# One identity pass for both heads in the levels of the RWKV solve

## The diff under test

One pass over both heads' banks stands in place of two passes. It waits for head 1's product, and counts both steps when it is done. The waits of TensorE and the pass ahead of the levels are as they were.

```diff
                     for l in range(1, LEVELS):
-                        for h in range(2):
-                            MP.wait(dve, i, f"y{h}{l}")
-                            plus_one(one_more[:, h], h)
-                            MV.done(dve, f"y{h}{l}")
+                        MP.wait(dve, i, f"y1{l}")
+                        step(dve.tensor_tensor(one_more, k.ps[:, 0:2, 0:TC * L].rearrange("p h (t n) -> p h t n", t=TC),
+                                               eye64.unsqueeze(1).unsqueeze(1).to_broadcast([P, 2, TC, L]), ALU.add))
+                        MV.done(dve, f"y0{l}")
+                        MV.done(dve, f"y1{l}")
                         if l == 3 and i:
                             tail(i - 1)
                         if ahead:
```

## The computation

```python
def _rwkv_step(state, inp):
    r_t, w_t, k_t, v_t, kk_t, a_t = inp
    sa = jnp.einsum("bhvk,bhk->bhv", state, -kk_t)
    state = (state * w_t[:, :, None, :] + sa[..., None] * (kk_t * a_t)[:, :, None, :]
             + v_t[..., None] * k_t[:, :, None, :])
    out = jnp.einsum("bhvk,bhk->bhv", state, r_t)
    return state, out

...
    _, out = lax.scan(_rwkv_step, s0, tuple(seq_first(t) for t in (r, decay, k, v, kk, a)))
```

## Baseline

| what | before |
|---|---|
| time, median of 3 runs | 4177.96 us (4177.8 to 4178.89) |
| the profiled execution's own time | 4177.56 us |
| its span | 4175.5 us |
| mean granted TensorE clock | 0.908 |
| TensorE busy, 1190 to 1230 us | 35.71 us of 40 |
| VectorE busy, 1190 to 1230 us | 25.09 us of 40 |
| granted clock, 1190 to 1230 us | 0.92 |
| granted clock, 1237 to 1257 us (levels of one pair) | 0.99 |

### Profiler output for the unedited kernel

One profiled execution on the slowest core, in us unless ns is written; L12 is line 12 of the kernel. 1 busy time (PEld: TensorE's weight loads), 2 busy tenths in 40 slices (PEclk: granted clock), 3 DMA queues, 4 the chain that ended last, 5 costly groups with the idle time before them and its releaser, 6 DMA issues. The chain is left out here.

```text
span 4175.5 us, 49364 instructions
## 1 busy us (share of the span) xinstructions
PE 3527.8 (84%) x20300; PEld 1868.6 (45%) x20300; DVE 1399.2 (34%) x2334; ACT 727.9 (17%) x1285; POOL 82.0 (2%) x68
## 2 busy tenths in 40 slices
PE   8998889979788888989678478999968847699996
PEld 3433554334377733434234344545433334455453
DVE  1112841221166514671355822101025483311011
ACT  0002430110233401000331120111124121111110
POOL 0000000000022100000000000000000000000000
PEclk9999889989899989999889588999988967799998
DMA  4221112120311034662102026999970210399996
GB/s 158 81 96 49 42 72 85 61 96 38 138 34 42 18 116 156 240 252 73 62 1 98 23 82 250 429 429 429 428 313 5 81 41 20 145 426 429 429 429 279
DMA packets 130035, 696.66 MB, mean 167 GB/s; under 512 B 13072, under 2 KB 18704, under 8 KB 99664
## 3 DMA queue, kind: packets, MB, share of 16 engines
q1 hardware_dynamic: 110176, 650.13, 38.7%
q10 hardware_dynamic: 17392, 35.85, 2.3%
q0 software_dynamic: 2304, 8.39, 0.6%
HBM read 652.91 MB, written 41.42 MB: 166 GB/s over the span
## 5 line engine op out<-in xcount | busy, mean ns | idle before, releaser
L190 PE MATMUL banks<-work_a,weight_ring 128*128 128x512 f32 x1280 | 569.5, 607 | 64.3 <-PEq L140 40.5
L190 PE MATMUL banks<-residual,weight_ring 128*128 128x512 f32 x1280 | 561.7, 601 | 44.2 <-PEq L140 44.2
L2658 PE MATMUL banks<-weight_ring,work_c 128*64 128x512 f32 x2240 | 493.4, 593 | 25.2 <-DMA weight_ring<-in_w 23.4
L190 PEld LDWEIGHTS banks<-work_a,weight_ring 128*128 128x128 f32 x1280 | 248.7, 195 | 384.5 <-issue 360.8
L190 PEld LDWEIGHTS banks<-residual,weight_ring 128*128 128x128 f32 x1280 | 245.7, 193 | 355.2 <-issue 355.2
L190 PE MATMUL banks<-work_b,weight_ring 128*128 128x512 f32 x768 | 334.3, 593 | 4.9 <-DVE work_b L412 2.9
L2658 PEld LDWEIGHTS banks<-weight_ring,work_c 128*64 128x64 f32 x2240 | 176.7, 137 | 333.9 <-issue 286.9
L2647 PE MATMUL banks<-tmp,work_b 128*128 128x128 f32 x2368 | 278.5, 279 | 34.4 <-DVEq L2740 34.4
L2647 PEld LDWEIGHTS banks<-tmp,work_b 128*128 128x128 f32 x2368 | 271.4, 194 | 63.1 <-DVEq L2740 34.7
L2748 DVE TENSOR_TENSOR tmp<-tmp,banks 128x512 f32<-128x512 f32 x35 | 37.9, 1082 | 725.0 <-PE banks L2658 725.0
L2673 PE MATMUL banks<-weight_ring,tmp 128*64 128x512 f32 x1120 | 248.0, 594 | 29.1 <-ACT tmp L2705 29.1
(11 more groups left out here) (547 smaller groups left out, 3673.8 us busy)
## 6 DMA issues: line engine op xcount, KB each, us to landing
weight_ring<-in_w SPq DMA_DIRECT2D x210, 2048.0 KB, 17.6
weight_ring<-in_conv_w_in SPq DMA_DIRECT2D x16, 2048.0 KB, 12.8
work_b<-in_w_ada_chunks SPq DMA_DIRECT2D x12, 2048.0 KB, 7.4
work_c<-in_w_ada_chunks SPq DMA_DIRECT2D x12, 2048.0 KB, 7.5
expert_rows<-work_c ACTq DMA_DIRECT2D x35, 512.0 KB, 10.5
weight_ring<-in_ple_gate SPq DMA_DIRECT2D x8, 2048.0 KB, 11.4
weight_ring<-in_rwkv_w_rkvz SPq DMA_DIRECT2D x8, 2048.0 KB, 9.1
rwkv_scratch<-tmp ACTq DMA_DIRECT2D x48, 256.0 KB, 2.0
```

Source lines behind the costliest of these rows:

```text
L190: last = pe.matmul(bank, w[:, c, m:m + size], src[:, c, :], start=(c == 0), stop=(c == kc - 1))
L2658: ins = pe.matmul(k.ps[side[h], 2 + j, :], xb[:, c, side[h]], slots[j][h][:, c, :], start=(c == 0), stop=(c == DC - 1))
```

## Timing with the edit

The kernel needs nearly the same time, 0.35% more.

The kernel after takes 4191.99 us (median of 10 runs, 4189.47 to 4196.37), the kernel before 4177.88 us beside it (median of 10, 4173.15 to 4183.43). The ratio is 1.0035 with a 95% interval of 1.0027 to 1.0044, so it is slower by 11.3 to 18.4 us (0.0027 and 0.0044 of 4177.88). The profiled executions took 4190.75 us after and 4177.56 us before.

A forecast was written before the change was run, and what follows sets the result against it. TensorE was taken to set the pace level by level, with VectorE's pass as link. Losses of 13.0 (levels 1, 3), 4.7 (level 5) and 1.6 us (unfilled places) sum to 19.3 us: 4197.5 us, between 4189 and 4208.

The forecast's parts named there:

- lost overlap: RWKV heads' solve: the joint pass must wait for head 1's y, so TensorE restarts later; 19.3 us in all.
- The gap in levels 1 and 3: Levels 1 and 3 of eight pairs: head 0's result ready 0.81 us later, 16 x 0.81 = 13.0 us lost.
- Level 5: Level 5 of eight pairs: y ends 0.34 us before TensorE's restart; joint pass loses 8 x 0.59 = 4.7 us.
- The places without a filling product: Level 2 of the first pair and level 4 of the last: no product fills the wait, 1.6 us lost.
- Levels 2 and 4 of the other pairs: TensorE has variance products or next pair's sums there, so the later joint pass costs nothing.
- What could have turned the sign: VectorE's backlog sets the pace, so 0.16 us in each of 40 levels comes back: 6 us, to 4172 us.
- The granted clock: TensorE's clock: if the extra gaps also lower it, the loss is more than 19.3 us; no size given.

## Afterwards

### Why the prediction was right, and by how much it was off

**What was forecast.** Slower, because VectorE's pass with the identity is a link in TensorE's chain, and a joint pass can't start until the `y` product of head 1 is done; 19.3 us, to 4197.5 us (4177.96 + 19.3 is 4197.3). Measured were 4191.99 us, 14.1 us more than the 4177.88 us of the kernel before in the same runs, with an interval of 11.3 to 18.4 us. **The main cause of the slowdown is this lost overlap.** In levels 1, 3 and 5 of all eight pairs of heads TensorE now stands still for 0.85 us between its `y` products and the next ones; before, the gap was 0.12 us in 17 of these 24 places. All gaps together grew by 16.0 us. With the joint pass in levels 1, 3 and 5 alone the kernel lost the same within the noise (4193.7 against 4176.46 us); with it in levels 2 and 4 alone it lost nothing that shows (4179.07 us).

**Which part of the lost overlap it is.** With two passes of the old length that both wait for head 1's product the gap was 0.58 to 0.59 us, and the kernel took 4182.55 us. So about two thirds of the 0.73 us more are the wait (0.47). The last third (0.26), by difference, is that the joint pass takes 0.692 us where head 0's alone took 0.424. The Trainium skill, in "VectorE: DVE Perf Modes", section on the TRN2 errata, gives an fp32 tensor_tensor add as (N + 151) / 0.96 ns; the estimates by it are 690.6 ns for 512 columns and 424 ns for 256. The trace agrees, with 692 and 424 ns, here with a source in PSUM.

**The gap in levels 1 and 3 was mis-sized.** The forecast was 0.81 us for each of 16 gaps, 13.0 us. They grew by 5.87 + 5.45 = 11.3 us. The step that was off took 0.12 us from the end of the `y` products to VectorE's start, like the hand-over from VectorE back to TensorE. It is 0.05 us in the trace of the new kernel (1252.92 to 1252.97 us in one level), so 0.85 - 0.12 = 0.73 us remain. And two of the eight gaps of level 3 had already been 0.28 and 0.39 us, as VectorE was late there.

**Level 5** was forecast to lose 8 x 0.59 = 4.7 us, and lost 4.38. The gap of before was taken as 0.34 us in all pairs; it was 0.12 in three, 0.34 in four and 0.70 in one, 0.30 on average, which adds 0.3 us to the loss. The smaller hand-over takes 0.6 us off.

**The places without a filling product were wrong.** In levels 2 and 4 TensorE has products for another pair between `y` and the products that wait for the pass, but not in level 2 of the first pair and level 4 of the last. These two were forecast to lose 1.6 us together, from a gap of 0.12 us. They lost 0.27. The kernel before already stood still there: level 2 of the first pair,

```profile
1158.38 1.10 PE L1273 MATMUL banks<-weight_ring 64*64 64x64 f32 x32
...
1159.17 0.48 DVE L1501 TENSOR_SCALAR work_c<-weight_ring,pair_params 128x512 f32<-128x512 f32 x1
...
1159.80 1.00 DVE L1556 TENSOR_TENSOR work_c<-banks,head_consts 128x256 f32<-128x256 f32 x2
...
1160.34 0.68 PE L1285 MATMUL banks<-work_c,weight_ring 64*64 64x64 f32 x16 [0.86 <-DVEq L971]
```

VectorE was at its preparation of the next pair until 1159.65, after the `y` products had ended at 1159.48, so the passes had no overlap to lose. Level 4 of the last pair had a gap of 0.59 us before and has 0.85 after.

**Levels 2 and 4 of the other pairs cost nothing**, as forecast: the products for another pair fill the time, and TensorE's gap stayed at 1.09 and 1.84 us.

**What could have turned the sign** was that the 0.16 us that VectorE saves in each level, 6 us in all, come back. VectorE does save: its passes took 27.7 us in place of 33.9. But in levels 1, 3 and 5 VectorE mostly waits for TensorE's `y` products, so its saving falls into its own idle time. Where it was late something did come back: with the joint pass in levels 2 and 4 alone the gaps of levels 3 and 5 fell by 0.42 and 1.40 us, while those of levels 2 and 4 grew by 0.5 and 0.3. The idea was right in those places and too small by far to turn the sum.

**The total.** The gaps add up to 16.0 us where 19.3 were forecast; the interval of the measured 14.1 us (11.3 to 18.4) holds the one and not quite the other. The two profiled executions differ by 13.4 us because parts that the change doesn't touch were 4.9 us shorter in the one of after (6.2 less behind the part with the eight pairs, 1.3 more ahead of it), while that part took 18.3 us more. Second traces showed no such difference behind it (2705.6 us after, 2702.7 before).

**The granted clock.** That the gaps also lower it was named as a possible extra, without a size. It is at most a small one. In the part with the eight pairs the changed kernel's two traces show 72.8 and 70.7 us at 1.2 GHz, the old kernel's 68.2 and 66.4. Two stretches of 3.4 us at that clock, in the chunk chains of the third and fourth pair (the products that carry the state from chunk to chunk), are in all three traces with the joint pass in levels 1, 3 and 5 and in no trace of the old kernel. But outside the gaps this part took only 0.5 us more on average, 311.6 against 311.1 us, over two traces of each kernel.

### What to carry to other kernels

One pass over two tiles saves VectorE its fixed cost (here 2 x 424 - 692 = 156 ns), but it puts off the first result to after the last input. Compare the 156 ns with what the consumer then waits more: here 0.73 us, of which 0.47 are the overlap with the second product and 0.26 the longer pass. Merge where the consumer has other work in between (merging in levels 2 and 4 alone neither cost nor gained anything that the times show), and split where it waits. The Trainium skill, in "Perfetto Trace Analysis", section "Optimizing Scalar/DVE Operations", says both: to group if the engine is saturated, and that breaking instructions up may help if it isn't and causes bubbles on others. The trace agrees with the second half: VectorE was busy for 25.09 of 40 us among the levels (1190 to 1230 us, kernel before), and joining its instructions made the bubbles. Before counting a lost overlap as one size in all places, look at each: where the engine came late already, nothing is lost.

### What the runs showed of the hardware that was not expected

- The hand-over is not the same both ways: from the modelled end of TensorE's last product to VectorE's start 0.05 us, from VectorE's end to TensorE's start 0.12 us (1253.66 to 1253.78).
- After the joint pass VectorE's own next instruction began 0.24 us later (1245.69 to 1245.93 in level 1 of the third pair). After two passes it was 0.14 us (1238.90 to 1239.04). What adds the 0.1 us, the second semaphore count behind the pass or another thing, wasn't tried.
- Identical code differs by some microseconds from execution to execution, and TensorE's clock goes with it. With the joint pass in levels 2 and 4 alone, eleven executions had spans from 4168.4 us, at a mean granted clock of 0.910, to 4186.5 us, at 0.904. A difference of less than 5 us is better read from the gaps, which came again to 0.2 us, than from the total.
